# Second stage of a hybrid Hyena, FNet and RG-LRU layer on eight cores: its items listed anew

## The diff under test

The list of the second stage is written out by hand. "tr" is split into "tr" (TensorE) and "trm" (VectorE); "Ve"/"Vo" into the DFT products and "Vem"/"Vom" (VectorE's spectral products); the next recurrent block's stream is laid out by an item of its own ("rgL"); loads have items too ("cl" chunks, "kl"/"km" spectra). "ya", "yb" and "yc" become items of single weight tiles; all of "yb" and seven tiles of "yc" stand ahead of the last "own" or beside it, and "ya" closes the sum. The merged result takes the room of buffers that the second stage no longer needs. Left out below: the same renaming in the bookkeeping of weight tiles and in TensorE's transposes.

```diff
@@ -346,24 +346,24 @@
 
 def second_half():
 
-    fills = iter([("ry", j) for j in range(KD)] + [("g", j) for j in range(3 * KD)])
-
-    def fill(count):
-        return [x for _, x in zip(range(count), fills)]
-
-    s = [("tr", 0, 0), ("rgG", 0), ("vbe", 0, 0), ("x2", 0), ("x2", 1), ("x2", 2), ("x2", 3), ("rgE", 0)]
-    s += [("vbo", 0, 0)] + fill(2) + [("Ve", 0, 0), ("rgM", 0)] + fill(3) + [("rgT", 0)] + fill(1)
-    s += [("rgS", 0), ("rgG", 1), ("rgE", 1), ("Vo", 0, 0), ("rgM", 1), ("tr", 0, 1), ("inv", 0), ("rgT", 1), ("rgS", 1)]
-    s += [("ibf", 0), ("rgG", 2), ("rgE", 2)] + fill(8) + [("rgM", 2), ("vbe", 0, 1), ("rgT", 2)] + fill(2)
-    s += [("rgS", 2), ("rgG", 3), ("rgE", 3), ("vbo", 0, 1)] + fill(2) + [("rgM", 3), ("Ve", 0, 1), ("rgT", 3), ("rgS", 3)]
-    s += [("rgG", 4), ("rgE", 4), ("Vo", 0, 1), ("rgM", 4), ("tr", 1, 0), ("own", 0), ("rgT", 4), ("rgS", 4)]
-    s += [("vbe", 1, 0), ("rgG", 5), ("rgE", 5), ("vbo", 1, 0), ("ownm", 0), ("rgM", 5), ("Ve", 1, 0), ("rgT", 5), ("rgS", 5)]
-    s += [("rgG", 6), ("rgE", 6), ("Vo", 1, 0), ("rgM", 6), ("tr", 1, 1), ("inv", 1), ("rgT", 6), ("rgS", 6)]
-    s += [("ibf", 1), ("rgG", 7), ("rgE", 7)] + fill(8) + [("rgM", 7), ("vbe", 1, 1), ("rgT", 7), ("rgS", 7)] + fill(3)
-    s += [("vbo", 1, 1)] + list(fills) + [("Ve", 1, 1), ("Vo", 1, 1), ("own", 1), ("ownm", 1)]
-    s += [("ya", 0), ("yb", 0)]
-    s += [("yc", 0)]
-    return s
+    return [("rgG", 0), ("rgE", 0), ("tr", 0, 0), ("ry", 0), ("trm", 0, 0), ("ry", 1), ("vbe", 0, 0), ("kl", 0),
+            ("rgM", 0), ("rgL", 1), ("vbo", 0, 0), ("rgT", 0), ("rgS", 0), ("g", 8), ("cl", 1), ("g", 9), ("x2", 0),
+            ("g", 10), ("rgG", 1), ("km", 0), ("rgE", 1), ("Ve", 0, 0), ("ry", 2), ("g", 11), ("Vem", 0, 0),
+            ("rgM", 1), ("rgL", 2), ("g", 12), ("Vo", 0, 0), ("rgT", 1), ("rgG", 2), ("tr", 0, 1), ("cl", 2),
+            ("rgS", 1), ("rgE", 2), ("Vom", 0, 0), ("ry", 3), ("trm", 0, 1), ("rgM", 2), ("inv", 0), ("rgT", 2),
+            ("rgL", 3), ("rgS", 2), ("g", 13), ("ibf", 0), ("g", 14), ("vbe", 0, 1), ("g", 15), ("rgG", 3),
+            ("rgE", 3), ("ry", 4), ("ry", 5), ("g", 16), ("kl", 1), ("g", 17), ("rgM", 3), ("rgL", 4), ("g", 18),
+            ("vbo", 0, 1), ("g", 19), ("rgT", 3), ("rgS", 3), ("g", 20), ("rgG", 4), ("rgE", 4), ("Ve", 0, 1),
+            ("Vem", 0, 1), ("km", 1), ("ry", 6), ("g", 21), ("rgM", 4), ("rgL", 5), ("kl", 2), ("Vo", 0, 1),
+            ("Vom", 0, 1), ("rgT", 4), ("rgS", 4), ("g", 22), ("x2", 1), ("rgG", 5), ("rgE", 5), ("tr", 1, 0),
+            ("trm", 1, 0), ("vbe", 1, 0), ("rgM", 5), ("vbo", 1, 0), ("ry", 7), ("rgT", 5), ("rgL", 6), ("rgS", 5),
+            ("g", 23), ("own", 0), ("rgG", 6), ("Ve", 1, 0), ("ownm", 0), ("rgE", 6), ("Vem", 1, 0), ("rgM", 6),
+            ("km", 2), ("g", 0), ("cl", 3), ("g", 1), ("Vo", 1, 0), ("kl", 3), ("rgL", 7), ("inv", 1), ("Vom", 1, 0),
+            ("rgT", 6), ("tr", 1, 1), ("rgS", 6), ("g", 2), ("trm", 1, 1), ("ibf", 1), ("rgG", 7), ("yb", 0),
+            ("rgE", 7), ("yb", 1), ("rgM", 7), ("g", 3), ("g", 4), ("vbe", 1, 1), ("x2", 2), ("g", 5), ("yb", 2),
+            ("rgT", 7), ("g", 6), ("rgS", 7), ("g", 7), ("yb", 3), ("Ve", 1, 1), ("Vem", 1, 1), ("km", 3), ("yc", 0),
+            ("yc", 1), ("vbo", 1, 1), ("yc", 2), ("yc", 3), ("yc", 4), ("yc", 5), ("Vo", 1, 1), ("Vom", 1, 1),
+            ("x2", 3), ("yc", 6), ("own", 1), ("ownm", 1), ("yc", 7), ("ya", 0), ("ya", 1), ("ya", 2), ("ya", 3)]
 
 
@@ -391,10 +391,7 @@
             s.append(("fn", i))
         if kind == "split":
             s.append(("split", i))
-    s += OWN_PROJ
-    for name, count in (("a", CH), ("b", CH), ("c", KD), ("o", KD)):
-        s += [(name, j) for j in range(count)]
-    return s + FFN
+    return s + OWN_TILES + [("o", j) for j in range(KD)] + FFN
 
 
@@ -428,14 +425,16 @@
             a += [("gate", i, w, t) for w in range(2) for t in range(PAIRS)]
         if kind == "tr":
             b += [("tr", i, x, t) for x in TR_CHUNKS[rest[0]] for t in range(2)]
-        if kind in ("Ve", "Vo"):
+        if kind in V_BINS:
             b += [("V", i, rest[0], f) for f in V_BINS[kind]]
         if kind == "inv":
             b += [("I", i, f) for f in BIN_ORDER]
         if kind == "own":
             b += [("own", 2 * i), ("own", 2 * i + 1)]
-        if kind in ("ya", "yb", "yc"):
-            b += [(kind, j) for j in range(KD)]
+        if kind in ("ya", "yb"):
+            b += [(kind, 2 * i), (kind, 2 * i + 1)]
+        if kind == "yc":
+            b.append((kind, i))
     a += [("o", j) for j in range(KD)] + [("n2", 0)]
     a += [x for x in FFN if x[0] != "dn"] + [("n3", 0)]
@@ -540,7 +539,6 @@
         k_in = [sb(mixers, f"k_in{s}", [P, 2, HC]) for s in range(K_IN)]
         mixers.close()
         tail = ExitStack()
-        merged, m_tmp = sb(tail, "merged", [P, KD, OWN]), sb(tail, "m_tmp", [P, 4, OWN])
         x1 = sb(tail, "x1", [P, KD, OWN])
         h2, sq2, rstd2 = sb(tail, "h2", [P, KD, OWN]), sb(tail, "sq2", [P, KD, OWN]), sb(tail, "rstd2", [P, 2, OWN])
@@ -548,6 +546,8 @@
         tail.close()
         st.close()
         z_tok = vt
+        merged = x1t[:].rearrange("p j c -> p (j c)")[:, 0:KD * OWN].rearrange("p (k t) -> p k t", k=KD)
+        m_tmp = xr[:, 0:4 * OWN].rearrange("p (a t) -> p a t", a=4)
 
         fcs = h_own[:, :, :].rearrange("p k t -> p (k t)")[:, 0:CH * 2 * OWN].rearrange("p (g t) -> p g t", g=CH)
@@ -732,25 +731,19 @@
 
             for item in PH2:
                 kind, i = item[0], item[1]
-                if kind in ("x2", "ry", "g"):
+                if item in OWN_TILES:
                     stream_to(TILE[item] + RAW)
-                if kind == "tr":
-                    n_u += 1
-                    if n_u < 2 * HALVES:
-                        load_chunks(n_u)
-                    if n_u == 1:
+                if kind == "cl":
+                    load_chunks(i)
+                if kind == "kl":
+                    if i == 0:
                         sp.wait_ge(first_over, 1)
                         sp.wait_ge(ada_used, MOD_TILES)
-                if kind == "vbe":
-                    load_spectra(BINS * n_v, BINS * n_v + K_IN)
-                if kind in V_BINS:
-                    load_spectra(BINS * n_v + K_IN if kind == "Ve" else BINS * n_v + len(EVEN_BINS),
-                                 BINS * n_v + (len(EVEN_BINS) if kind == "Ve" else BINS))
-                    n_v += kind == "Vo"
+                    load_spectra(BINS * i, BINS * i + K_IN)
+                if kind == "km":
+                    load_spectra(BINS * i + K_IN, BINS * (i + 1))
             sp.wait_ge(za_made, CH)
             sp.dma_start(x1[:], dr["x_own"]).then_inc(xown_in, 16)
-            stream_to(TILE["o", 0])
-
             sp.wait_ge(rg_done, KD)
             sp.dma_start(dr["state_out"], state[:]).then_inc(y_stored, 16)
...
@@ -1000,28 +991,25 @@
                                          xr[:, k * OWN:(k + 1) * OWN], start=True, stop=True)
                             ins.then_inc(A.done_sem(u), 1)
                 if kind in ("ya", "yb"):
-                    if kind == "ya":
+                    if item == ("ya", 0):
                         pe.wait_ge(za_made, CH)
-                    z = za if kind == "ya" else zb
-                    for j in range(KD):
-                        t = TILE[kind[1], j // 2]
-                        raw_loaded(pe, t)
-                        own_product(B, (kind, j), OWN, lambda k: z[:, k, :],
-                                    lambda k: raw[t % RAW][:, (j % 2 * CH + k) * P:(j % 2 * CH + k + 1) * P], CH)
+                    z, t = za if kind == "ya" else zb, TILE[item]
+                    raw_loaded(pe, t)
+                    for c in range(2):
+                        own_product(B, (kind, 2 * i + c), OWN, lambda k: z[:, k, :],
+                                    lambda k: raw[t % RAW][:, (c * CH + k) * P:(c * CH + k + 1) * P], CH)
                 if kind == "yc":
-                    pe.wait_ge(rg_done, KD)
-                    for j in range(KD):
-                        t = TILE["c", j]
-                        raw_loaded(pe, t)
-                        own_product(B, ("yc", j), OWN, lambda k: zc[:, k, :],
-                                    lambda k: raw[t % RAW][:, k * P:(k + 1) * P], KD)
-
-            pe.wait_ge(merged_made, KD)
+                    if i == 0:
+                        pe.wait_ge(rg_done, KD)
+                    t = TILE[item]
+                    raw_loaded(pe, t)
+                    own_product(B, item, OWN, lambda k: zc[:, k, :], lambda k: raw[t % RAW][:, k * P:(k + 1) * P], KD)
+
             for j in range(KD):
                 t = TILE["o", j]
                 raw_loaded(pe, t)
                 own_product(A, ("o", j), OWN, lambda k: merged[:, k, :], lambda k: raw[t % RAW][:, k * P:(k + 1) * P],
-                            KD)
+                            KD, None if j else merged_made)
 
             def norm_sums(u, count):
```

(47 more changed lines are left out.)

## The program it belongs to

```python
h = rmsnorm(x, n1) * (1 + sc1) + sh1
u_hy, u_fn, u_rx, u_ry, u_g = jnp.split(h @ w_in, SPLITS, axis=-1)
y_a = hyena_branch(u_hy, ...) @ w_a        # two long convolutions by FFT: z = x1*(conv(v)); z = x2*(conv(z))
y_b = fnet_branch(u_fn) @ w_b              # real part of a 2-D FFT
h_f, h_b = rglru_scan(xr, ..., forward), rglru_scan(xr, ..., backward)   # gates by 8 blocks of 128 channels
y_c = ((h_f + h_b) * jax.nn.gelu(u_ry)) @ w_c
ga, gb, gc = jnp.split(jax.nn.sigmoid(u_g), 3, axis=-1)
x = x + g1 * ((ga * y_a + gb * y_b + gc * y_c) @ w_o)
h = rmsnorm(x, n2) * (1 + sc2) + sh2
x = x + g2 * ((silu(gate) * up) @ w_down)
```

## Where the time went without the edit

| | us |
|---|---|
| median of 3 runs | 976.6 (964.08 to 1009.81) |
| the profiled execution's own time | 973.48 |
| its span on the slowest core (core 4) | 971.7 |
| spans of the eight cores | 952.4 to 971.7 |
| busy, core 4: TensorE / VectorE / ScalarE | 827.3 / 607.9 / 315.3 |

### Profiler output for the unedited kernel

How to read it: one execution, slowest core, us unless ns; L and a number is a source line. 1 busy time by engine, 2 the same in 40 slices (tenths; PEclk the granted TensorE clock), 3 DMA queues, 4 the chain that set the end, 5 groups by cost and what they waited for, 6 DMA issues and landing times.

```text
span 971.7 us, 11374 instructions; the slowest of 8 cores (952.4 to 971.7 us)
## 1 busy us (share of the span) xinstructions
PE 827.3 (85%) x4256; PEld 728.3 (75%) x4256; DVE 607.9 (63%) x1003; ACT 315.3 (32%) x560; POOL 19.0 (2%) x39
## 2 busy tenths in 40 slices
PE   1997999899979959948689868678869989999995
PEld 0665788778857848848579757558859989999994
DVE  2588987887799899955667888869662321000002
ACT  3535421321323322442757955546200020000001
POOL 0000000000000000000000000000000000000000
PEclk9998988878879979979889979879989999999998
DMA  8479354346245357784607641403614765777772
GB/s 245 152 238 281 87 178 124 120 138 214 73 149 169 103 178 224 242 260 145 220 23 233 200 147 60 135 1 120 205 55 144 230 198 174 222 230 222 230 224 72
DMA packets 53378, 161.93 MB, mean 167 GB/s; under 512 B 5862, under 2 KB 16571, under 8 KB 52428
## 3 DMA queue, kind: packets, MB, share of 16 engines
q1 hardware_dynamic: 38428, 126.53, 42.7%
q0 software_dynamic: 5040, 25.24, 7.3%
q10 hardware_dynamic: 9856, 9.44, 2.8%
HBM read 142.65 MB, written 18.53 MB: 166 GB/s over the span
## 4 chain that ended last, share of the span: by engine, by line
PE 53%; DVE 24%; ACT 9%; issue 6%; DMA 5%; DVEq 1%; SPq 1%; ACTq 0%; POOL 0%; POOLq 0%
PE ps L929 20%; PE ps L1043 5%; PE ps L804 4%; PE ps L805 4%; PE ps L806 4%; DMA raw<-in_weights 4%; PE ps L902 4%; PE ps L986 3%; DVE temps L1502 2%; DVE temps L1503 2%; DVE taps L1319 2%; DVE raw L1422 2%; PE ps L844 1%; DVE spec L1511 1%; PE ps L999 1%
## 5 line engine op out<-in xcount | busy, mean ns | idle before, releaser
L929 PE MATMUL ps<-h,raw 128*128 128x171 f32 x704 | 108.0, 311 | 2.8 <-DVE h L1616 2.8
L804 PE MATMUL ps<-h_hi,w_hi 128*128 128x512 f32 x256 | 108.9, 425 | 1.4 <-DVE w_lo L1439 1.0
L929 PEld LDWEIGHTS ps<-h,raw 128*128 128x128 f32 x704 | 105.0, 192 | 3.5 <-issue 3.0
L805 PE MATMUL ps<-h_lo,w_hi 128*128 128x512 f32 x256 | 106.9, 417 | 0.0
L806 PE MATMUL ps<-h_hi,w_lo 128*128 128x512 f32 x256 | 106.7, 417 | 0.0
L929 PE MATMUL ps<-h_own,raw 128*128 128x171 f32 (+1 forms) x576 | 89.9, 318 | 18.6 <-DMA raw<-in_weights 17.3
L929 PEld LDWEIGHTS ps<-h_own,raw 128*128 128x128 f32 x576 | 88.2, 197 | 19.7 <-DMA raw<-in_weights 17.8
L1631 DVE TENSOR_TENSOR acts<-acts,ps 128x171 f32<-128x171 f32 x22 | 7.3, 333 | 138.8 <-PE ps L929 138.8
L1174 ACT ACTIVATE kst<-ps 128x512 f32<-128x512 f32 (+1 forms) x40 | 22.2, 555 | 162.0 <-PE ps L902 156.8
L804 PEld LDWEIGHTS ps<-h_hi,w_hi 128*128 128x128 f32 x256 | 53.1, 207 | 14.5 <-issue 3.8
L902 PE MATMUL ps<-ab,fwd 128*128 128x256 f32 x256 | 63.7, 407 | 0.0
(11 more groups left out here) (222 smaller groups left out, 1338.5 us busy)
## 6 DMA issues: line engine op xcount, KB each, us to landing
raw<-in_weights SPq DMA_DIRECT2D x194, 512.0 KB, 4.7
k_in<-scratch_k_s SPq DMA_DIRECT2D x36, 256.0 KB, 5.2
scratch_u_s<-u_out POOLq DMA_DIRECT2D x16, 512.0 KB, 3.7
scratch_k_s<-kst ACTq DMA_DIRECT2D x32, 256.0 KB, 4.3
r_mats<-in_r_mats POOLq DMA_DIRECT2D x8, 896.0 KB, 6.3
x_tok<-in_x SPq DMA_DIRECT2D x8, 512.0 KB, 15.0
u_in<-scratch_u_s SPq DMA_DIRECT2D x8, 512.0 KB, 5.5
x_new<-scratch_u_s POOLq DMA_DIRECT2D x8, 512.0 KB, 4.2
```

Source lines behind the costliest of these rows:

```text
L804: mm(out, w_pair[0], x_pair[0], start=first, stop=False)
L805: mm(out, w_pair[0], x_pair[1], start=False, stop=False)
L929: ins = mm(ring.place(u)[:, 0:width], w_at(k), x_at(k), start=k == 0, stop=k == count - 1)
```

## Expected

The prediction took TensorE and VectorE waiting for each other in fixed item orders, then output products run alone, to bound the stage. It took 976.6 - 26, about 950 us, with 8 chances in 10 of 932 to 969 us.

## Measured

New time over old: 0.948, so faster.

The new kernel takes 927.87 us against 976.02 us (medians of ten runs each); over the fast executions alone, those in which neither die fell behind the other at a lower granted clock, the ratio is 0.948, 95% interval 0.939 to 0.958, and the ratios of the experiments are taken in the same way. The profiled execution took 910.93 us, and its slowest core's span is 909.1 us.

The account below looks back on a forecast made before the run.

Parts of the forecast that it names:

- TensorE has the most work but waits 63.8 us from 435 to 738 us, and the output products then run bare: Second stage: TensorE works 239.2 of 303.0 us, VectorE 221.5; then 39 us of output products with VectorE mostly free.
- 88 of 128 matmuls leave the bare stretch, which is 25.9 us, and they fit into idle time: Stage's end: FNet product and seven of eight recurrent tiles move ahead of or beside the last inverse product, filling TensorE's waits.
- 26 us saved, idle time falls from 63.8 to about 38 us: TensorE from 435 to 738 us: moved products fill waits, saving 26 us; VectorE's 221.5 + 13.7 us over 342 leave room.
- the waits named there: TensorE's candidate waits: 8.6 us before spectral products, 12.1 at transposes, 11.5 at gates; 32.2 us together.
- The weight wait of 17.3 us at the start stays: Start of the second stage: TensorE's 17.3 us wait for weights was claimed to remain after the change.
- The other way, in which denser interleaving lengthens each recurrent block by 6 us, 999 us: Recurrent loop: fixed item order and shared banks add 48 us over eight blocks, less 26; slower by over 2%: 0.09.

## Review

### Why the prediction was right in its direction and wrong in its size

The main cause of the measured outcome: the 36 projection tiles of the second stage, which need nothing but their weights, were dealt out over the intervals between the recurrent blocks' gates (6, 3, 4, 7, 4, 2, 3 tiles and 7 behind the last, instead of 10, 0, 10, 2, 0, 0, 0 and 14), within a new order of the recurrent and Hyena items, and so fill TensorE's waits there. The second stage, from the last matmul of the first stage to the first product with w_o, fell from 376.1 to 325.7 us (median of the eight cores), 50.4 us. With the projections put back in clumps in the new kernel, and all else left, 43.7 us of that were lost, and with the load queue kept in order as well 35.8 us; what then remained of the change gained 14.6 us.

How far this goes has a limit. In that run TensorE was idle 37.9 us at the gates, where it was idle 18.5 us in the kernel before and 8.2 in the kernel after: the old clumps are a worse fit to the new order of the items than to the old. The spread in the old order was not run, so the share of the spread by itself and that of the new order with it are not shown apart. What the runs do show is that without the spread the new order and the split items add nothing to what moving the products (10.4 us) and reordering the loads (about 7.6 us) gain singly in the old list, as all four together gained 14.6 us.

The moved output products and the split items add to it: taken back singly in the new kernel they cost 21.3 and 17.7 us. The parts don't add up to 50.4 us, since each is worth more beside the others.

Point by point:

- **TensorE has the most work but waits 63.8 us from 435 to 738 us, and the output products then run bare: right.** On core 0 TensorE was idle 76.2 us between the first gate product and the first w_o product, and 29.9 us after the change.
- **88 of 128 matmuls leave the bare stretch, which is 25.9 us, and they fit into idle time: right as the size of what leaves, wrong as what it is worth.** The bare stretch, between the last inverse product and the product with w_o, fell from 39.3 to 11.5 us, 27.8 us. But with those products alone moved, in the old list, the stage was 10.4 us shorter: the 70.6 us ahead of the stretch held only 10.5 us of idle time, and 17.6 us came back there. In the new list they are worth 21.3 us, and there the projections have moved forward out of their way: 29 of 36 projection tiles (464 instructions of 16 a tile) run ahead of the last block's gates instead of 22 (352).
- **26 us saved, idle time falls from 63.8 to about 38 us: the step that failed.** It counted only what the moved products could fill and held the rest of the idle time fixed. On core 0 the idle time of the stage fell by 46.3 us (76.2 to 29.9), 42.4 of them ahead of the last gates, where no output product stands: that stretch went from 257.7 to 220.8 us. Of the waits named there, those at the gates and transposes (11.5 and 12.1 us), it didn't ask which item of the new list would stand in front of each, and it left out those ahead of the inverse transforms and the first inverse product (13.3 us on core 0, 2.4 after). The new places of the projections got no term at all. The split items were named as helpful and got none; taken back they cost 17.7 us.
- **The weight wait of 17.3 us at the start stays: wrong, a term put at nothing.** On core 0 the waits for weight tiles were 15.9 us before, 14.9 of them one wait, and 7.6 us after. The long one came from the order of one queue: the load of the fifth weight tile stood behind the first spectra and behind a wait for the end of the first stage. With the first spectra queued behind four projections instead, in the old list, it was 2.6 us and the stage 9.4 us shorter, about 1.8 of which come from the new end of the stage and not from the loads. The diff showed this, since the new list has "kl" 0 behind two "ry" tiles.
- **The other way, in which denser interleaving lengthens each recurrent block by 6 us, 999 us: didn't happen.** From the first gates to those of the last block the seven intervals took 5.3 us less in the mean (36.9 / 7).
- **Not in the prediction: the clock.** TensorE paused less after the change, and the clock that it was granted is higher. The gate matmuls to the last gates, core 0, before:

```profile
L999 PE MATMUL ps<-xr,r_mats 128*128 128x171 f32 x223 | 43.2, 358 | 18.5 <-issue 10.6 <-ACTq L1097 5.5 <-ACT r_b L1217 2.0
```

and after:

```profile
L990 PE MATMUL ps<-xr,r_mats 128*128 128x171 f32 x223 | 36.0, 318 | 8.2 <-DVE u_out L1474 3.9 <-issue 3.5 <-ACT g_o L1192 0.8
```

The same 223 instructions take 7.2 us less, 318 ns in the mean instead of 358; the mean granted clock of that stretch rose from 0.87 to 0.95, a mean over times at 1.2 and at 2.4 GHz. In the bare stretch after the change, where TensorE didn't pause, it was 1.00; with the output products put back, in a stretch of 73.2 us of which TensorE was idle 26.5, it was 0.81. Over the whole stage TensorE's busy time is 8.2 us less. The Trainium skill, TensorE: Matmul & The Clock Gate, Part 1: The HAM clock gate, says that the throttled state is the default and that activity releases it. The trace agrees: to the last gates TensorE was idle 63.9 us at a granted clock of 0.87, and after the change 21.5 us at 0.95.

The split of the 54.5 us on core 0 (367.6 to 313.1): 46.3 us of idle time and 8.2 us of busy time, which goes with the clock.

The Trainium skill, Perfetto Trace Analysis, Optimization Strategy, advises to interleave regimes in which different engines are the most contended. Here the two stretches differ more in VectorE's load than in the busiest engine: to the last gates TensorE worked 193.76 and VectorE 190.95 of 257.7 us, in the bare stretch 37.63 and 13.86 of 39.3 us. Interleaving them did pay, 10.4 us in the old list and 21.3 us in the new.

### What to carry to other kernels

When engines walk one fixed list, price a reordering by idle time, wait by wait: for each wait of the busiest engine, look up which independent item the new list puts in front of it. Work that depends on nothing (here projections that need only weights) can go in front of any of them, and counting its tiles between the fixed points of the loop, before and after, is a quick look at the diff that would have pointed at the part of the gain that this prediction missed. A place for filler is good or bad only beside the items around it: a clump of eight projections behind the inverse transform left a wait of 0.8 us at the next gates and 3.0 us at those after, and ahead of it 2.9 and 15.2 us. Moving work out of a bare end gains only the idle time of the place it goes to (10 us of 27), unless what filled that place moves forward too. Read the load queue as an engine of its own: here a wait that stood in it held up the weight tile behind it, and TensorE, for 14.9 us.

### What the runs showed that I had not expected

- The parts of one reordering are far from additive: singly on the old list 10.4 us (products) and 9.4 us (loads, 1.8 of them from the new end of the stage), singly taken off the new list 21.3 us (products), 17.7 us (split) and 43.7 us (spread).
- A wait removed early isn't lost later in this kernel as much as I feared: of 12.3 us taken from the first weight wait, 3.1 us came back at the next gates, and about 8 us reached the end of the stage.
- Transforms, inverse and output products share one ring of four PSUM banks, and no single wait for a bank is long: in the new kernel the largest waits of TensorE for VectorE to free one are 5.5 us at a transpose and 3.8 us at a projection behind FNet tiles.
- The load queue still holds TensorE up after the change: on the slowest core it waits 6.8 us for a weight tile of the recurrent product, whose load stands behind spectra that wait for VectorE.
